# Second attention: scores and values of two heads issued as a pair on TensorE

## The edit

Scores are issued for two heads together, in even steps, the even head first and the odd head right behind it into the other bank. Values are issued for two heads together, in odd steps from step 3 on, key block by key block with the two heads in turn; the first of a pair thus comes a step later than before. The transposes stay one head per step.

```diff
@@ -2093,17 +2093,34 @@
             part(None, 3, 1, 0)
 
             pe.wait_ge(q2_kept, 3)
+            def score_pair(k):
+                n, h = divmod(k, HEADS)
+                lo_, hi_ = max(n - 1, 0), min(n + 2, TILES)
+                pe.wait_ge(qm_kept, 2)
+                if k:
+                    pe.wait_ge(c2_max, k)
+                for i in range(2):
+                    half = slice(i * DH2, (i + 1) * DH2)
+                    pe.matmul(ps[:, i, 0:(hi_ - lo_) * P], q2T[half, h // 2, n * P:(n + 1) * P],
+                              k2T[half, (h + i) // GROUP, lo_ * P:hi_ * P], start=True, stop=True).then_inc(c2_full, 1)
+
+            def value_pair(j):
+                n, h = divmod(j, HEADS)
+                lo_, hi_ = max(n - 1, 0), min(n + 2, TILES)
+                pe.wait_ge(c2_keptT, j + 2)
+                if h == 0 and n >= 1:
+                    pe.wait_ge(ya_kept, n)
+                for m in range(hi_ - lo_):
+                    for i in range(2):
+                        mm = pe.matmul(ps[i * DH2:(i + 1) * DH2, 3, (h // 2) * P:(h // 2 + 1) * P],
+                                       v2[:, lo_ + m, ((h + i) // GROUP) * DH2:((h + i) // GROUP + 1) * DH2],
+                                       pT2(j + i, (m + 1) * P)[:, m * P:(m + 1) * P], start=(m == 0), stop=(lo_ + m == hi_ - 1))
+                        if lo_ + m == hi_ - 1:
+                            mm.then_inc(c2_out, 1)
+
             for k in range(U1 + 2):
-                if k < U1:
-                    n, h = divmod(k, HEADS)
-                    lo_, hi_ = max(n - 1, 0), min(n + 2, TILES)
-                    half = slice((h % 2) * DH2, (h % 2 + 1) * DH2)
-                    if k >= 2:
-                        pe.wait_ge(c2_max, k - 1)
-                    else:
-                        pe.wait_ge(qm_kept, k + 1)
-                    pe.matmul(ps[:, k % 2, 0:(hi_ - lo_) * P], q2T[half, h // 2, n * P:(n + 1) * P],
-                              k2T[half, h // GROUP, lo_ * P:hi_ * P], start=True, stop=True).then_inc(c2_full, 1)
+                if k < U1 and k % 2 == 0:
+                    score_pair(k)
                 if 1 <= k <= U1:
                     j = k - 1
                     n, h = divmod(j, HEADS)
@@ -2116,18 +2133,8 @@
                     for m in range(hi_ - lo_):
                         mm = pe.transpose(ps[:, 2, m * P:(m + 1) * P], sc2(j, (m + 1) * P)[:, m * P:(m + 1) * P], ident[:, :])
                     mm.then_inc(c2_turned, 1)
-                if k >= 2:
-                    j = k - 2
-                    n, h = divmod(j, HEADS)
-                    lo_, hi_ = max(n - 1, 0), min(n + 2, TILES)
-                    pe.wait_ge(c2_keptT, j + 1)
-                    if h == 0 and n >= 1:
-                        pe.wait_ge(ya_kept, n)
-                    for m in range(hi_ - lo_):
-                        mm = pe.matmul(ps[(h % 2) * DH2:(h % 2 + 1) * DH2, 3, (h // 2) * P:(h // 2 + 1) * P],
-                                       v2[:, lo_ + m, (h // GROUP) * DH2:(h // GROUP + 1) * DH2],
-                                       pT2(j, (m + 1) * P)[:, m * P:(m + 1) * P], start=(m == 0), stop=(lo_ + m == hi_ - 1))
-                    mm.then_inc(c2_out, 1)
+                if k >= 3 and k % 2:
+                    value_pair(k - 3)
                 if ENDED.get(k) == VM:
                     pe.wait_ge(gate_rows, 2)
                     for n, src in enumerate((arow, nmrow)):
```

## The computation

```python
def windowed_gqa(q, k, v, q_gain, k_gain, rel_table, sink):
    ...
    scores = jnp.einsum('bnqkgd,bnskd->bkgnqs', qb, kw).astype(jnp.float32)
    ...
    scores = jnp.where(valid, scores + bias, NEG_INF_2)
    ...
    probs = jax.nn.softmax(jnp.concatenate([scores, sink_col], axis=-1), axis=-1)[..., :-1]
    out = jnp.einsum('bkgnqs,bnskd->bnqkgd', probs.astype(v.dtype), vw)
```

## Baseline

| what | before |
|---|---|
| median of 3 runs | 2285.16 us (2284.2 to 2285.91) |
| the profiled execution's own time | 2284.88 us |
| its span | 2283.0 us |
| PE busy | 2037.0 us (89%) |
| PEld busy | 1446.5 us (63%) |
| DVE, ACT, POOL busy | 672.9, 590.4, 678.4 us |
| PE in the chain that ended last | 68% |
| score line L2105 and value line L2127 in that chain | 1% each |

### Its profile

One profiled execution on the slowest core, in us unless ns is written; L12 is line 12 of the kernel. 1 busy time (PEld: TensorE's weight loads), 2 busy tenths in 40 slices (PEclk: granted clock), 3 DMA queues, 4 the chain that ended last, 5 costly groups with the idle time before them and its releaser, 6 DMA issues.

```text
span 2283.0 us, 29374 instructions
## 1 busy us (share of the span) xinstructions
PE 2037.0 (89%) x10746; PEld 1446.5 (63%) x10747; DVE 672.9 (29%) x1145; ACT 590.4 (26%) x987; POOL 678.4 (30%) x383
## 2 busy tenths in 40 slices
PE   8987899999999999999999989997893887778884
PEld 7864688888888878888887756775782322222221
DVE  2348631110052243111007685124546000000002
ACT  2126333332212222333221325444420000000000
POOL 4421134444514434444451522222230000000000
PEclk9998999999999999999999989999896899999997
DMA  7311023332313324333231311210116899999996
GB/s 213 108 56 39 19 93 101 94 99 93 130 54 95 105 77 121 101 92 101 92 129 45 117 56 56 65 56 19 55 62 242 342 426 427 427 426 426 425 423 242
DMA packets 155405, 362.43 MB, mean 159 GB/s; under 512 B 16671, under 2 KB 88991, under 8 KB 130752
## 3 DMA queue, kind: packets, MB, share of 16 engines
q1 hardware_dynamic: 142880, 341.35, 40.5%
q10 hardware_dynamic: 7664, 11.64, 1.9%
q0 software_dynamic: 4784, 8.40, 1.0%
HBM read 355.58 MB, written 14.68 MB: 162 GB/s over the span
## 4 chain that ended last, share of the span: by engine, by line
PE 68%; DMA 16%; DVE 12%; issue 2%; ACT 1%; POOL 1%; SPq 0%; POOLq 0%; DVEq 0%; ACTq 0%
PE ps L1755 19%; PE ps L1757 18%; PE ps L1756 18%; DMA wpair<-l_expert 14%; PE ps L2239 5%; PE ps L2170 1%; DVE hres L1131 1%; DVE qkm L1406 1%; PE ps L2105 1%; DVE nmax L1209 1%; PE ps L2127 1%; POOL wlo L981 1%; DMA xg<-x2d,nowi 1%; DVE attn L1219 1%; PE ps L2151 1%
## 5 line engine op out<-in xcount | busy, mean ns | idle before, releaser
L981 POOL TENSOR_TENSOR wlo<-wraw,whi 128x1024 fp32r<-128x1024 f32 (+2 forms) x244 | 574.0, 2357 | 959.5 <-ACT whi L615 958.9
L1755 PE MATMUL ps<-xhi,whi 128*128 128x512 f32 (+2 forms) x1196 | 463.8, 388 | 3.2 <-ACT som L839 2.5
L1757 PE MATMUL ps<-xhi,wlo 128*128 128x512 f32 (+2 forms) x1196 | 460.5, 385 | 0.0
L1756 PE MATMUL ps<-xlo,whi 128*128 128x512 f32 (+2 forms) x1196 | 460.2, 385 | 0.0
L615 ACT CAST whi<-wraw 128x1024 fp32r<-128x1024 f32 (+2 forms) x244 | 245.9, 1014 | 608.0 <-PE ps L1757 581.4
L2239 PE MATMUL ps<-wpair,mx 128*32 128x512 f32 (+1 forms) x2048 | 249.9, 637 | 73.4 <-DMA wpair<-l_expert 72.1
L1755 PEld LDWEIGHTS ps<-xhi,whi 128*128 128x128 f32 x1196 | 226.2, 189 | 50.4 <-issue 7.5
L1757 PEld LDWEIGHTS ps<-xhi,wlo 128*128 128x128 f32 x1196 | 225.9, 189 | 44.1
L1756 PEld LDWEIGHTS ps<-xlo,whi 128*128 128x128 f32 x1196 | 226.2, 189 | 43.0
L2239 PEld LDWEIGHTS ps<-wpair,mx 128*32 128x32 f32 x2048 | 75.1, 116 | 247.2 <-issue 246.7
L1064 POOL COPY nowi<-idx 128x1 uint32 (+1 forms) x33 | 6.2, 187 | 479.5 <-DVE ybuf L1727 430.0
(11 more groups left out here) (403 smaller groups left out, 2370.7 us busy)
## 6 DMA issues: line engine op xcount, KB each, us to landing
wpair<-l_expert SPq DMA_DIRECT2D x192, 1024.0 KB, 25.4
wraw<-ffn_w_gate SPq DMA_DIRECT2D x88, 256.0 KB, 2.8
wraw<-ffn_w_up SPq DMA_DIRECT2D x88, 256.0 KB, 3.0
wraw<-ffn_w_down SPq DMA_DIRECT2D x44, 512.0 KB, 3.5
wraw<-w_in SPq DMA_DIRECT2D x36, 512.0 KB, 3.5
wraw<-attn_w_qkv SPq DMA_DIRECT2D x24, 512.0 KB, 9.1
wraw<-conv_w_in SPq DMA_DIRECT2D x96, 128.0 KB, 2.2
wraw<-attn_w_o SPq DMA_DIRECT2D x8, 512.0 KB, 3.5
```

The source lines that it names most:

```text
L981: pool.tensor_tensor(l, wraw[:, s, :, 0:cols], h.bitcast(F32), ALU.subtract).then_inc(w_lo, 1)
L1755: pe.matmul(dst, ahi, bhi, start=start, stop=False)
L1756: pe.matmul(dst, ahi, blo, start=False, stop=False)
L1757: return pe.matmul(dst, alo, bhi, start=False, stop=stop)
```

## Timing with the edit

The kernel now needs 0.82% less time.

The changed kernel takes 2267.22 us (median of 4 runs, 2264.74 to 2270.31), the kernel before 2285.53 us beside it (2284.2 to 2289.49). The ratio is 0.9918, with a 95% interval of 0.99 to 0.9936. The profiled execution took 2270.31 us, its span is 2268.5 us.

What follows compares the result with a forecast made beforehand. The prediction took TensorE to bound the kernel in the attention steps. Savings of 22.8 us less 4 us for waits on VectorE were written as about 18.5 us, giving 2266.5 us, range 2261 to 2278 us.

Steps and rivals of the forecast that it cites:

- savings of 22.8 us: Sum over eight pairs of heads with 384 keys and eight with 256, if scores and values both overlap.
- Saving of a pair: Score and value matmuls: a pair costs what one head costs, saving 1.64 us with 384 keys, 1.21 us with 256.
- Loss in the first ten steps: TensorE waits 11.9 us there for VectorE's scaled probabilities, so part of the saving is lost: 4 us taken off.
- Overlap of two halves of the rows: Two score matmuls reading partitions 0 to 63 and 64 to 127 overlap; taken as likely; values alone give about 9 us.
- The way to the slower side: Neither kind overlaps, later values delay ScalarE's copies: 16 times about 0.5 us, 8 us more, 2293 us; slower: chance 0.06.
- The rival that odd heads' scores, ready a step earlier, bring the gain: From the experiments: VectorE and ScalarE hold TensorE up less; with scores single, 2283 to 2286 us; no chance given.

## Looking back

### Why the prediction was right

The forecast was 2266.5 us, 18.5 us or so less than before. The kernel took 2267.22 us, 18.3 us less than before in the same series. The main cause of the gain is the one it named: the score matmuls of two heads, and their value matmuls, now run side by side on two halves of TensorE, and from the tenth head on, where TensorE was busy for 155.0 of 160.1 us, it sets the pace. Four score instructions take 0.85 us, as two did (0.84), and twelve value instructions 0.81 us, as six did (0.80). With both scores put on the same half they took 1.49 us, with both values on the same half 1.45 us. With both edits together the 32 attention steps took 241.2 us, with the change 229.9 us, and before it 249.9 us. So 11.3 of the 20.0 us are overlap.

That the total came out so close is in part luck: two terms were off in opposite ways. The forecast added up savings of 22.8 us; by the chain rows the 16 pairs could save 28.2 us. It took off 4 us; about 9 us were lost. Its own sum, 22.8 less 4, is 18.8 us and not the 18.5 us that it wrote, which matters little here.

**Saving of a pair, too small.** The forecast took off one score and one values row per pair: 1.64 us with 384 keys, 1.21 us with 256. The chain shows 1.97 and 1.55 us. What was missing is that a pair also switches less often between kinds of matmul. Behind values, the first matmul of the projection takes 0.43 us, behind transposes or its own kind 0.23 us; this 0.2 us is now paid once per pair and not twice. Transposes behind projection matmuls take 0.33 us, behind a score 0.48 us; this saves another 0.15 us. Pairing without any overlap shows the share directly: a pair of 384 keys takes 1.48 + 0.48 + 0.23 + 0.33 + 1.45 + 0.43 = 4.40 us against 5.10 us before, 0.70 us less. The other 1.27 us of the 1.97 are overlap.

**Loss in the first ten steps, too small.** The forecast took off 4 us there, because TensorE waits for VectorE. By the rows of the later steps, the five pairs here could have saved four times 1.55 and once 1.97 us, an estimate of 8.2 us. From the scaled probabilities of head 0 to those of head 9 the kernel went from 79.5 to 77.5 us: 2.0 us. VectorE, with the convolution between its two attention tasks, was busy for 67.7 us of this stretch, and the chain of waits goes to and fro between the two engines. TensorE had 5.0 us less to do, and its wait for the scaled probabilities grew from 11.9 to 14.8 us. Paired heads without any overlap took 77.9 us here, so the overlap itself was worth only 0.4 us. About 6 us were lost, not 4. How much of this is VectorE and how much the granted clock, 0.91 without overlap and 0.85 with it, is not shown.

**Loss in the later steps, left out.** From head 10 on eleven pairs could save seven times 1.97 and four times 1.55 us, 20.0 us. The stretch became 17.3 us shorter. The difference lies in waits that came later than the work ahead of them: for ScalarE's sigmoids 4.1 and 0.6 us after 2.5 us, and for its last copy of probabilities 2.6 us after 2.0 us, 2.8 us in all.

**Overlap of two halves of the rows.** The forecast had no row for it and took it as likely. It holds: 0.85 us for both heads' scores, 1.49 us when both read the same rows.

**The way to the slower side.** The forecast feared that without overlap the later values would hold up ScalarE's copies, half a microsecond per odd step. Pairing without overlap was still faster than before, by 0.0006 to 0.0028 of the time, and TensorE's wait for those copies was 2.6 us in one place in all 32 steps, against 2.0 us before.

The rival that odd heads' scores, ready a step earlier, bring the gain does not hold: with values paired and scores one head at a time, the steps took 240.1 us against 249.9 us.

One thing stays open. In the experiments the whole time fell by 1 to 5 us less than the 32 steps in their traces (pairing without overlap: 3.7 us against 8.7 us). They were timed in other series, in which the kernel before took 2283.06 and 2282.31 us and not 2285.53 us, and no trace of the kernel before was taken there. The stages around the steps also differ between traces, by 9 us before them and 4 us behind, whatever was paired. The shares of overlap and pairing are therefore read from the chain rows, which repeat to 0.01 us where the chain stays on TensorE, and not from the differences of whole times.

### What to carry to other kernels

Where a matmul uses only 64 rows or only 64 columns of the array and TensorE sets the pace, issue two that use opposite halves next to each other: here the second was nearly free (0.85 us for two scores, 0.84 us for one), and each switch saved added 0.15 to 0.2 us. Multiply the saving only by those steps in which TensorE is the last to be ready; where it waits for another engine, count little (here 2.0 us of an estimated 8.2 us). Before trusting a total that fits, check its terms, since two errors can cancel.

### What the runs showed of the hardware

With the values of a pair issued head by head, eight value instructions took 0.59 us, the same as block by block, though the first four all use one half of the columns and the last four the other. By the single records of the trace they started in pairs, 13 ns apart. With both heads on one half the eight took 1.02 us and started one by one, 109 ns apart from the second on. So TensorE did not hold the second head back until the first was done. With twelve instructions, six per half, the same order took 1.07 us against 0.81 us block by block and 1.45 us on one half: the second head's six started 0.275 us behind the first head's six, so there the running ahead reached only part of the way. The Trainium skill, page "TensorE: Matmul & The Clock Gate", section "The mechanism", says that weight loads are pulled ahead of running matmuls within a window when they go to other rows or to the spare weight buffer; the weight loads of the eight agree with that, since they too start in pairs, 14 ns apart. The same section says that matmuls themselves start in program order; the 0.59 us and the starts in pairs do not agree with that.

From matmuls on 64 columns back to the whole array, the first projection matmul took 0.43 us in the chains before and after, not the 0.23 us that it took behind transposes, so this switch cost 0.20 us. The Trainium skill, page "TensorEngine Tiling (Array Packing)", section "Key Properties", says that changing the tiling mode drains the engine; the trace agrees with its 0.20 us.
